# A decoder layer on one core: the sums of activation quadrants of blocks 1 and 2 move from the up stage to the first slabs of the down stage

**Profile.** How to read it: one execution, slowest core, us unless ns; L and a number is a source line. 1 busy time by engine, 2 the same in 40 slices (tenths; PEclk the granted TensorE clock), 3 DMA queues, 4 the chain that set the end, 5 groups by cost and what they waited for, 6 DMA issues and landing times.

```text
span 2425.3 us, 33170 instructions
## 1 busy us (share of the span) xinstructions
PE 2367.1 (98%) x11944; PEld 1924.0 (79%) x11944; DVE 1429.5 (59%) x2099; ACT 955.1 (39%) x1300; POOL 226.4 (9%) x219
## 2 busy tenths in 40 slices
PE   5999999999999999999999999999999999999998
PEld 3688877787888888888888888888888877888866
DVE  4758566668846654446854854445769755333476
ACT  2333322226544243335644333334656323233344
POOL 0022011110003100000002200000002400000002
PEclk8999999999999999999999999999999999999999
DMA  8832389767552223336543223334765322222476
GB/s 286 278 97 71 130 276 314 247 214 234 157 147 71 87 78 95 104 95 195 176 143 92 84 78 95 99 95 133 223 220 152 104 80 70 86 78 79 140 271 205
DMA packets 372057, 356.45 MB, mean 147 GB/s; under 512 B 13656, under 2 KB 305020, under 8 KB 371927
## 3 DMA queue, kind: packets, MB, share of 16 engines
q1 hardware_dynamic: 332116, 261.42, 36.0%
q0 software_dynamic: 15872, 58.74, 6.7%
q10 hardware_dynamic: 23956, 34.81, 4.3%
HBM read 323.78 MB, written 31.14 MB: 146 GB/s over the span
## 4 chain that ended last, share of the span: by engine, by line
PE 84%; DVE 6%; DMA 4%; issue 3%; ACT 1%; POOL 1%; ACTq 0%; DVEq 0%; SPq 0%; POOLq 0%
PE banks L2218 19%; PE banks L2220 19%; PE banks L2219 18%; PE banks L2310 4%; PE banks L2312 4%; PE banks L2311 4%; PE banks L2283 2%; PE banks L2284 2%; PE banks L2285 2%; PE banks L2098 1%; DMA raw<-wd_scratch 1%; DVE w_lo L1551 1%; DMA down_rows<-in_w_down_dram 1%; DMA stage<-in_w_ada_dram 1%; PE banks L2232 1%
## 5 line engine op out<-in xcount | busy, mean ns | idle before, releaser
L2218 PE MATMUL banks<-hT_hi,w_lo 128*128 128x512 f32 x2176 | 858.9, 395 | 3.9 <-DVE w_lo L1551 1.7
L2220 PE MATMUL banks<-hT_hi,w_hi 128*128 128x512 f32 x2176 | 847.7, 390 | 0.0
L2219 PE MATMUL banks<-hT_lo,w_hi 128*128 128x512 f32 x2176 | 847.4, 389 | 0.0
L1551 DVE TENSOR_TENSOR w_lo<-raw,w_hi 128x1024 fp32r<-128x1024 f32 x312 | 394.7, 1265 | 320.1 <-ACT w_hi L992 316.9
L2218 PEld LDWEIGHTS banks<-hT_hi,w_lo 128*128 128x128 f32 x2176 | 408.6, 188 | 100.4 <-issue 9.3
L2220 PEld LDWEIGHTS banks<-hT_hi,w_hi 128*128 128x128 f32 x2176 | 408.5, 188 | 86.5
L2219 PEld LDWEIGHTS banks<-hT_lo,w_hi 128*128 128x128 f32 x2176 | 408.9, 188 | 81.3
L992 ACT ACTIVATE w_hi<-raw 128x1024 fp32r<-128x1024 f32 x306 | 322.3, 1053 | 308.3 <-PE banks L2220 167.2
L2310 PE MATMUL banks<-w_lo,part 128*128 128x512 f32 x616 | 243.8, 396 | 3.2 <-DVE w_lo L1725 2.9
L2312 PE MATMUL banks<-w_hi,part 128*128 128x512 f32 x616 | 240.1, 390 | 0.0
L2311 PE MATMUL banks<-w_hi,part 128*128 128x512 f32 x616 | 239.8, 389 | 0.0
(11 more groups left out here) (370 smaller groups left out, 2290.6 us busy)
## 6 DMA issues: line engine op xcount, KB each, us to landing
raw<-in_w_gate_up_dram SPq DMA_DIRECT2D x176, 512.0 KB, 3.7
raw<-wd_scratch SPq DMA_DIRECT2D x140, 512.0 KB, 4.1
raw<-in_w_in_dram SPq DMA_DIRECT2D x96, 512.0 KB, 3.8
ada_stage<-in_w_ada_dram ACTq DMA_DIRECT2D x8, 2048.0 KB
raw<-in_w_out_dram SPq DMA_DIRECT2D x32, 512.0 KB, 3.5
in_stage<-in_w_in_dram ACTq DMA_DIRECT2D x6, 2048.0 KB
wd_tmp<-in_w_down_dram POOLq DMA_DIRECT2D x11, 1024.0 KB, 6.6
down_rows<-in_w_down_dram POOLq DMA_DIRECT2D x11, 1024.0 KB, 6.6
```

Source lines behind the costliest of these rows:

```text
L1551: ve.tensor_tensor(w_lo[:, s % 2], raw[:, s % 2], w_hi[:, s % 2].bitcast(F32), ALU.subtract).then_inc(lo_done.sem, 1)
L2218: mm(out, w_lo[:, slot, k, :], rhs_hi[:, r, :], start=start and n == 0, stop=False)
L2219: mm(out, w_hi[:, slot, k, :], rhs_lo[:, r, :], start=False, stop=False)
L2220: ins = mm(out, w_hi[:, slot, k, :], rhs_hi[:, r, :], start=False, stop=stop and last)
```

**Old kernel.**

| | us |
|---|---|
| median of 3 runs | 2434.53 |
| the profiled execution | 2427.21 |
| its span, first to last instruction | 2425.3 |
| PE busy in it | 2367.1 (98%) |
| DVE busy | 1429.5 (59%) |
| ACT busy | 955.1 (39%) |
| POOL busy | 226.4 (9%) |

**Computes.**

```
h    = rmsnorm(x, g_norm1) * (1 + sc1) + sh1           # sc, sh, gt: from silu(c) @ w_ada + b_ada
proj = h @ w_in                                        # q, k, v, o, two gates, u, vs
mix  = concat(mLSTM(q, k, v, gates) * sigmoid(o), gelu(u) * spatial_gate(gelu(vs)))
x    = x + gt1 * (mix @ w_out)
h2   = rmsnorm(x, g_norm2) * (1 + sc2) + sh2
a, b = split(h2 @ w_gate_up)
x    = x + gt2 * ((silu(a) * b) @ w_down)
y    = rmsnorm(x, g_final)
```

**Change tried.**

`quad_tile` and its two calls go. Blocks 1 and 2 call `quad_piece` at the steps of `SUMS_AT`, as blocks 0 and 3 do, and what waits for `quad_sum` in them waits for the piece that it needs: ACT's `high_part` for its own piece, POOL's first load of x for the ninth piece. The computation and its result are the same.

```diff
@@ pool_block
-                    pool.wait_ge(quad_sum.sem, quad_sum.at(blk, 9 if first else 4 * QM))
+                    pool.wait_ge(quad_sum.sem, quad_sum.at(blk, 9))
@@ high_part (ACT)
-                    act.wait_ge(quad_sum.sem, quad_sum.at(blk, first if isinstance(blk, int) else 4 * QM))
+                    act.wait_ge(quad_sum.sem, quad_sum.at(blk, first))
@@ DVE
-            def quad_tile(blk, m):
-
-                for which in range(4):
-                    if which >= 2:
-                        ve.wait_ge(quad_sum.sem, quad_sum.at(blk, {2: 1, 3: 3}[which]) + m * 4)
-                    quad_total(blk, which, bass.ds(m, 1))
@@ gate_tile
-                    if not first and not last and kappa == 0 and not begins:
-                        quad_tile(blk, m + -1)
@@ the down stage
                 for n in range(NSEV + 1):
                     seven_out(blk, n)
-                    if n == 1 and not first and not last:
-                        quad_tile(blk, QM - 1)
                     if n + 2 < NSEV:
                         split_lo_seven(blk, n + 2)
                     elif n != NSEV - 1 and not last:
                         split_lo(blk, NSLAB + (n == NSEV))
-                    if (first or last) and n in SUMS_AT:
+                    if n in SUMS_AT:
```

**Forecast.** The prediction took PE, busy 98% of the span, as the bound. Stalls of 0.6 + 2.0 us per block, 5.2 for both, less 0.8 given back, made +4.4 on the median: 2438.9, said as 2439; 8-in-10 range 2432 to 2444.

**After the run.** New time over old: 1.0022, so close to no change.

The changed kernel takes 2437.83 us (median of 20 runs, 2430.93 to 2443.52), the kernel before 2432.11 (20 runs, 2426.40 to 2437.93): a ratio of 1.0022, 95% interval 1.0012 to 1.0032, so 5.3 us more (2.9 to 7.8). The forecast was 4.4 us more.

A forecast was written before the change was run, and what follows sets the result against it.

The forecast's parts named there:

- The bound: Up stage of blocks 1 and 2: PE is full, so removing DVE's sums there gives back 0 us.
- The rival on DVE's total: Whole kernel: if DVE set the end, its saved time would give 2424 us; no chance of its own stated.
- The pieces and the lag: Down stage, slabs 11 to 15: pieces make DVE late, so PE pauses about 0.6 us per block.
- The loads of x and slab 18: Down stage: x's loads stretch slab 18's weights load to 6.5 us, so PE stalls 2.0 us per block.
- The time given back: Third term, late down stage: slab 18's pause lets DVE and ACT catch up, returning 0.85 us of block 1's 1.70.
- The stand-in: Block 0's down stage, already making its sums there and 3.60 us longer than block 2's, models new blocks 1 and 2.
- C: Second half of down stages: late x loads delay mean and scaling, PE pauses again; +6.9 us, 2441.4, chance 0.2.
- The sum: Down stages of blocks 1 and 2: 5.2 us of stalls less 0.8 given back, +4.4 us in all.

The follow-up runs named there:

- after_x_late: The changed kernel with only x's loads in blocks 1 and 2 moved behind the low parts of slabs 12, 12, 15 and 16; 2436.90 us.
- x_early: The changed kernel with x's four loads in the up stage in blocks 1 and 2, and P5's sums in another buffer; 2436.23 us.
- no_p3: The changed kernel with the last three pieces (9 to 11) left out in blocks 1 and 2; 2436.70 us.
- after: The changed kernel itself, against the kernel before; 2437.83 us, ratio 1.0022.
- late_p3: The changed kernel with the last three pieces in blocks 1 and 2 behind slabs 16 to 18 instead of 10 to 12; 2439.97 us.
- before_x_late: The kernel before with x's loads in blocks 1 and 2 behind the low parts of slabs 12, 12, 15 and 16; 2431.14 us.
- no_p3_x_late: The changed kernel without pieces 9 to 11 and with x's loads behind slabs 12, 12, 15 and 16, in blocks 1 and 2; 2432.16 us.
- x_early_late: The changed kernel with x's loads in the up stage and the last three pieces behind slabs 16 to 18, blocks 1 and 2; 2434.06 us.

**Why the prediction was right, point by point.**

**The bound.** Right: the up stage is PE's, 240.7 us before and after, and 14.2 us less of DVE's time gave nothing. Both stages together, DVE's busy time in block 1 fell by 3.4 us; the forecast had 5.3, and nothing in its sum hung on it. The rival on DVE's total (2424) had no part in it.

**The pieces and the lag.** Right in size. DVE runs without waiting from slab 6 to slab 15, and the small pauses cost 0.23 and 0.27 us, with the restarts behind them about 0.7 per block, where 0.6 was forecast. (In block 0 slabs 5 and 15 lose 0.36 and 0.40 us with the restarts, 0.76 of the 0.92 that the forecast gave them; no term of the sum hung on it.)

**The loads of x and slab 18.** Right in place and about in size: 1.71 and 1.46 us, 1.8 and 1.6 with the restart, for a forecast of 2.0. In all, slabs 11 to 18 cost about 4.8 us; the forecast was 5.2. The reason holds too: slab 15's low part has 0.06 us of lead, slab 18's load goes out when it is made and takes 6.2 and 5.9 us, where the forecast had 6.5; take away the stretch alone (after_x_late, x_early) and the pause is gone. What the forecast did not see is that DVE's lag is not the only way there: in no_p3 x's first loads stretch slab 15's load and take most of slab 15's lead without pieces 9 to 11. No run has x's loads there without any piece in the stage.

**The time given back.** The step that failed is the third term: "The pause at slab 18 lets DVE and ACT catch up", for which I took off 0.85 us in block 1 and nothing in block 2. The pauses from slab 23 on, with their restarts, cost block 1 0.24 us less than before and block 2 1.55 us more: 1.3 us more together, where the forecast had 0.85 less. The stand-in misled here. In block 0 slab 19's low part is 1.70 us ahead of PE after the pause; in blocks 1 and 2 it is 0.55 and 0.82, under the 0.95 that slab 23 asks for. Most of the difference is slab 19's load. In block 0 of the kernel before, the stand-in itself, it goes out 7.1 us ahead of PE's slab 18 and takes 6.0; in the new block 1 it goes out 6.9 us ahead and takes 6.7; x's last load goes out with slab 18's there, and not 0.55 us ahead of it. Pauses from slab 23 on in both blocks are what the prediction named as the sign of C. So C's effect came, at less than its price, and not by its reason: in x_early, where x's loads are far away, the same pauses stay, as long as the pieces take the lead and the mean is late.

**The sum.** 4.8 and 1.3 make up the 6.2 us of the two stages to a tenth, between the forecast (4.4) and C (6.9). The runs say 5.3 us, 2.9 to 7.8, and do not tell the two apart. That the forecast came out near is in part luck: its third term was 2.1 us off, almost half of the forecast change, and the spread of the runs hides that.

**What to carry to other kernels.**

Where one engine is full, an edit on another is worth only the lead that it gives or takes: look for the stretch in which the feeding chain is slower than the engine (here 11.2 us against 10.3, and 8.96 against 8.29), and count how much lead it is entered with. A stage of the same kernel that already works the new way is a good stand-in up to its first large pause, not behind it. A pause that one edit takes away can come back a few steps later (after_x_late), so read the whole stage and not the pause.

**What was not expected of the hardware.**

The order of two issues within some 1 us, x just ahead of or just behind a 512 KB load of weights, moved that load's time: slab 15's took 6.2 to 6.9 us with x's first load 0.5 us ahead of it (after, late_p3, no_p3) and 3.6 to 4.5 with it 0.7 us behind (before_x_late, no_p3_x_late, after_x_late). At slab 18, x's third load 1.9 us ahead or 0.6 behind moved the load from 6.2 to 3.5 us, and with slab 15's low part only just in time that was 1.5 to 1.7 us of PE's time per block (after against after_x_late).

The root on GpSimd, 128x4 elements, took 1.41 us in most of the traces, 1.04 with the mean early and 2.28 in late_p3 and x_early_late, and VectorE's and ScalarE's scaling wait for it. The Trainium skill, page "SBUF — State Buffer", section "SBUF: two separate sides", says that a VectorE operation with two SBUF inputs and a GpSimd operation that reads SBUF lock each other out for a whole instruction. VectorE does run such operations beside the root, but no run here varied them alone, so the cause stays open.
